# Short convolution and sums of squares taken from TensorE, and a weight ring of six smaller slots

## What was changed

The three taps of the short convolution move to ScalarE (first tap) and VectorE (two more, in f32), and the product with the gate to GpSimd. GpSimd also adds four squares to one, so that a norm takes two matmuls instead of eight, except for the very first norm. The ring has six slots of 2048 columns instead of five of 2816, and a block of down's weights is loaded in two halves of 1408 columns. Loads and stores of x, the weight copies and the taps of the long convolution are issued in smaller pieces, and layer 1's woven in projection has other places among the up projections. The core of the diff:

```diff
-NSLOT = 5
-SLOT = 2816
+NSLOT = 6
+SLOT = 2048
...
-            order += [("D", l, i, oc) for oc in range(NCH)]
+            order += [("D", l, i, oc) for oc in range(2 * NCH)]
...
-A_AFTER = [6, 7, 8, 9, 11, 12, 13, 14, 16, 18]
-CB_AFTER = 17
+A_AFTER = [6, 7, 8, 10, 11, 12, 14, 15, 16, 18]
...
-                    sp.wait_ge(s_cast[kind, l, u // 2 * 2], 16)
+                    n = CAST[kind, l, u // 2 if kind == "D" else u]
+                    sp.wait_ge(s_cast[n % NCAST], 16 * (n // NCAST + 1))
...
-                    src, n = sD[(l * 8 + u) * 128:(l * 8 + u + 1) * 128, :], 2816
+                    r = (l * 8 + u // 2) * 128
+                    src, n = sD[r:r + 128, u % 2 * 1408:u % 2 * 1408 + 1408], 1408
...
+                if n >= NCAST:
+                    pool.wait_ge(s_cast[n % NCAST], 16 * (n // NCAST))
+                pool.dma_start(out=dst, in_=src).then_inc(s_cast[n % NCAST], 16)
...
+            def add_squares(kind, n, hf):
+
+                k = SQ0[kind, n] + 4 * hf
+                m = 6 * (SUM[kind, n] - 1) + 3 * hf
+                a = var_t if kind == "n1" and n < NT else tmp[hf]
+                if kind == "n2" and hf == 0:
+
+                    l, i = n // NT, n % NT
+                    pool.wait_ge(s_s, 8 * NT if l == 1 else 4 * (NT + (i - 1 if i > 1 else 0)))
+                for c in (1, 2, 3):
+                    pool.wait_ge(s_sq, k + c + 1)
+                    if m + c > 1:
+                        pool.wait_ge(s_add, m + c - 1)
+                    nc.gpsimd.tensor_tensor(out=a[:] if c < 3 else sq[:, 3, :], in0=sq[:, 0, :] if c == 1 else a[:],
+                                            in1=sq[:, c, :], op=ALU.add).then_inc(s_add, 1)
...
+            def short_gate(gA, j):
+
+                pool.wait_ge(s_c2, 8 * gA + 2 * j + 2)
+                pool.wait_ge(s_gb, 4 * gA + j // 2 * 2 + 2)
+                i = gA % NT
+                nc.gpsimd.tensor_tensor(out=sT[:, j, i * T:(i + 1) * T], in0=tmp[j][:], in1=gbt[:, j % 2, :],
+                                        op=ALU.mult).then_inc(s_s, 1)
+
+            add_squares("n1", 1, 0)
+            add_squares("n1", 1, 1)
             for i in range(1, NT):
+                for j in range(4):
+                    short_gate(i - 1, j)
...
+                for k in range(3):
+                    if k > 0 and i + 1 < NT:
+                        add_squares("n1", i + 1, k - 1)
+                    for _ in range(FIRST[i][k]):
+                        cast(next(begun))
+                    if i == 2:
+                        load_taps(0, k)
...
+                add_squares("n2", l * NT, 0)
+                add_squares("n2", l * NT, 1)
...
-                        if i > 0 and j == (1 if l == 0 else 6):
-                            store_x(g - 1)
-                        if j == 9 and i > 0 and g + 1 < L * NT:
-                            load_x(g + 1)
+                        if i > 0 and j in ((1, 3) if l == 0 else (5, 7)):
+                            store_x(g - 1, 0 if j in (1, 5) else 1)
+                        if j in (10, 13) and i > 0 and g + 1 < L * NT:
+                            load_x(g + 1, (j - 10) // 3)
...
+                        if l == 0 and j in BESIDE[i]:
+                            if p > 0:
+                                pool.wait_ge(s_up, 2 * p)
+                            cast(next(begun))
...
+                        add_squares("n2", g + 1, 0)
+                        add_squares("n2", g + 1, 1)
...
+                    add_squares("n1", NT + g, 0)
...
+                    add_squares("n1", NT + g, 1)
...
-            def stat(kind, n, c):
...
-                pe.wait_ge(s_sq, k + 1)
-                nc.tensor.matmul(ps[:, bank, :], lhsT=ones1024[:], rhs=sq[:, k % 4, :],
-                                 start=c == 0, stop=c == NCH - 1).then_inc(s_sqc, 1)
...
+                pe.wait_ge(s_add, 6 * SUM[kind, n] + 3 * hf - 3)
+                nc.tensor.matmul(ps[:, bank, :], lhsT=ones1024[:], rhs=sq[:, 3, :], start=hf == 0,
+                                 stop=hf == 1).then_inc(s_st, 1)
...
-            def short_conv(gA, j0):
...
-                    if oc >= 3:
-                        stat("n2", g, oc - 3)
+                stat("n2", g, 0)
...
-                W = slot("D", l, i, oc)
+                W = slot("D", l, i, 2 * oc)
...
                 for fc in range(NF):
+                    if fc == 11:
+                        W = slot("D", l, i, 2 * oc + 1)
...
-                    first = 2 if i > 0 else 5
-                    if first <= u <= first + 3 and i + 1 < NT:
-                        stat("n1", i + 1, 2 * (u - first))
-                        stat("n1", i + 1, 2 * (u - first) + 1)
-                    if u == 8:
-                        short_conv(i, 0)
-                short_conv(i, 2)
+                    if u == (3 if i > 0 else 5) and i + 1 < NT:
+                        stat("n1", i + 1, 0)
+                    if u == (5 if i > 0 else 7) and i + 1 < NT:
+                        stat("n1", i + 1, 1)
...
-                for c in (5, 6, 7):
-                    stat("n2", l * NT, c)
+                stat("n2", l * NT, 1)
...
                         if i > 0 and j == 0:
-                            stat("n1", NT + g - 1, 6)
-                            stat("n1", NT + g - 1, 7)
+                            stat("n1", NT + g - 1, 1)
...
                         down(g, oc)
                         if oc == 0 and i + 1 < NT:
-                            for c in (5, 6, 7):
-                                stat("n2", g + 1, c)
+                            stat("n2", g + 1, 1)
                         if oc == 1 and i + 2 < NT:
                             ln_stats(g + 2)
-                        if oc >= 2:
-                            stat("n1", NT + g, oc - 2)
-                stat("n1", NT + l * NT + NT - 1, 6)
-                stat("n1", NT + l * NT + NT - 1, 7)
+                        if oc == 6:
+                            stat("n1", NT + g, 0)
+                stat("n1", NT + l * NT + NT - 1, 1)
...
-                    act.wait_ge(s_sqc, k - 3)
+
+                    was, m, d = SQUARE[k - 4]
+                    if was == "ln":
+                        act.wait_ge(s_lnq, 4 * m + d + 1)
+                    elif d % 4 == 3 or SUM[was, m] == 0:
+                        act.wait_ge(s_st, 2 * SUM[was, m] + d // 4 + 1)
+                    else:
+                        act.wait_ge(s_add, 6 * SUM[was, m] - 6 + d // 4 * 3 + max(d % 4, 1))
...
-                        act.wait_ge(s_cx, 4 * gA)
+                        act.wait_ge(s_s, 4 * gA - 2 + 2 * u)
...
+            def first_short(gA, j):
+
+                act.wait_ge(s_cx, 4 * gA + j + 1)
+                nc.scalar.activation(out=tmp[j][:], in_=cx[:, j, 2:2 + T], func=AF.Identity,
+                                     scale=pcol(gA // NT * PL + P_CBW + 3 * j + 2)).then_inc(s_c1, 1)
...
-                else:
-                    dve.wait_ge(s_gb, 4 * gA + 2 * u - 14)
-                    for j in (2 * u - 16, 2 * u - 15):
-                        dve.wait_ge(s_cvb, 4 * gA + j + 1)
-                        nc.vector.tensor_tensor(out=sT[:, j, i * T:(i + 1) * T], in0=ps[:, pair(gA, 9 + j // 2 * 2) + j % 2, :], in1=gbt[:, j % 2, :],
-                                                op=ALU.mult).then_inc(s_s, 1)
-                    if u == 9 and i + 1 < NT:
+                if u >= 6:
+                    short_taps(gA, u - 6)
+
+            def short_taps(gA, j):
+                l, i = gA // NT, gA % NT
+                w = l * PL + P_CBW + 3 * j
+                dve.wait_ge(s_c1, 4 * gA + j + 1)
+                for k in (1, 0):
+                    if k == 0:
+                        dve.wait_ge(s_c2, 8 * gA + 2 * j + 1)
+                    nc.vector.scalar_tensor_tensor(out=tmp[j][:], in0=cx[:, j, k:k + T], scalar=pcol(w + k), in1=tmp[j][:],
+                                                   op0=ALU.mult, op1=ALU.add).then_inc(s_c2, 1)
```

More of the change, by code:

```diff
@@ L1 @@
 import contextlib
+import itertools
 import numpy as np
@@ L42 @@
 P_CFW = 48
-PL = 180
+P_CBW = 180
+PL = 192
 P_GF = 2 * PL
@@ L102, in _prep_convs @@
                     tw[:, :, pi, :, :, s, po] = w[:, k].transpose(0, 2, 1, 3)
[L103 to L108, removed]
+    return tw.reshape(L * 128, 8192)
 def _stream():
@@ L179 @@
 NORMS = _norms()
+CASTS = [("O", 0, u) for u in range(4)] + [("U", 0, u) for u in range(NF)] + [("D", 0, u) for u in range(NCH)]
+CASTS += [("A", 1, u) for u in range(10)] + [("O", 1, u) for u in range(4)]
+CASTS += [("U", 1, u) for u in range(NF)] + [("D", 1, u) for u in range(NCH)]
+CAST = {name: n for n, name in enumerate(CASTS)}
+NCAST = 8
 CHAIN = {name: n for n, name in enumerate(NORMS)}
 SQ0 = _squares()
+SQUARE = [(kind, n, c) for kind, n in sorted(SQ0, key=lambda norm: SQ0[norm]) for c in range(4 if kind == "ln" else 8)]
+SUM = {norm: m for m, norm in enumerate(norm for norm in sorted(SQ0, key=lambda norm: SQ0[norm]) if norm[0] != "ln")}
```

(89 more changed lines are left out.)

214 lines of the change are left out of this document (89 added, 125 removed).

## What the kernel has to compute

```python
def rmsnorm(x, g):
    return x * lax.rsqrt(jnp.mean(x * x, axis=-1, keepdims=True) + EPS) * g

def token_mixer(h, ...):
    u = jnp.einsum("bsd,de->bse", h, w_in) + b_in            # 1024 -> 5 x 512
    a_val, a_gate, g_b, g_c, v_sc = jnp.split(u, ...)
    a = causal_dwconv(a_val * sigmoid(a_gate), conv_a_w) + conv_a_b   # 31 taps
    a = silu(layernorm(a, ln_a_g, ln_a_b))
    s = g_b * causal_dwconv(g_c * v_sc, conv_b_w)            # 3 taps: the short convolution
    return jnp.einsum("bse,ed->bsd", concat([a, s]), w_out)

def conv_ffn(h, ...):
    u = causal_dwconv(jnp.einsum("bsd,df->bsf", h, w_up), conv_f_w)   # 1024 -> 2 x 2816, 3 taps
    gate, val = jnp.split(u, 2)
    return jnp.einsum("bsf,fd->bsd", silu(gate) * val, w_down)

for l in range(2):
    x = x + token_mixer(rmsnorm(x, mix_norm_g[l]), ...)
    x = x + conv_ffn(rmsnorm(x, ffn_norm_g[l]), ...)
return rmsnorm(x, final_norm_g)
```

## Baseline

| what | value |
|---|---|
| median of 3 runs | 2992.69 us (2983.39 to 2993.08) |
| the profiled execution's own time | 3011.27 us |
| span in the profile (slowest core) | 3010.2 us |
| spans of the 8 cores | 2970.6 to 3010.2 us |
| TensorE busy | 2837.6 us (94%), 13188 matmuls |
| VectorE, ScalarE, GpSimd busy | 1888.7 us (63%), 1330.5 us (44%), 704.3 us (23%) |
| DMA | 165 GB/s mean |
| TensorE busy from 0 to 380 us | 340.19 us |
| TensorE busy from 500 to 1900 us | 1343.15 us of 1400 |
| TensorE busy from 2000 to 3010 us | 984.17 us of 1010 |

### Its profile

One profiled execution on the slowest core, in us unless ns is written; L12 is line 12 of the kernel. 1 busy time (PEld: TensorE's weight loads), 2 busy tenths in 40 slices (PEclk: granted clock), 3 DMA queues, 4 the chain that ended last, 5 costly groups with the idle time before them and its releaser, 6 DMA issues.

```text
span 3010.2 us, 44078 instructions; the slowest of 8 cores (2970.6 to 3010.2 us)
## 1 busy us (share of the span) xinstructions
PE 2837.6 (94%) x13188; PEld 1274.8 (42%) x13188; DVE 1888.7 (63%) x2712; ACT 1330.5 (44%) x2683; POOL 704.3 (23%) x912
## 2 busy tenths in 40 slices
PE   5999968999999999999989998799999999999998
PEld 2444433434444444444434444344444444444443
DVE  3666656575756657675664745676666758576664
ACT  2444445443444434444433433564454545454442
POOL 0000013231322213132221310142232314132231
PEclk8999979999999999999999999899999999999999
DMA  7679668585675748566574546244554646464643
GB/s 161 101 111 133 102 128 169 163 213 163 173 215 153 209 152 226 168 175 210 159 195 153 197 156 183 71 158 145 194 189 148 198 146 207 137 212 144 200 166 119
DMA packets 122324, 496.68 MB, mean 165 GB/s; under 512 B 11776, under 2 KB 11904, under 8 KB 120320
## 3 DMA queue, kind: packets, MB, share of 16 engines
q1 hardware_dynamic: 102752, 378.77, 39.3%
q0 software_dynamic: 19344, 115.09, 20.1%
HBM read 514.51 MB, written 77.99 MB: 197 GB/s over the span
## 4 chain that ended last, share of the span: by engine, by line
PE 77%; DMA 11%; DVE 5%; issue 4%; ACT 2%; POOL 0%; SPq 0%; DVEq 0%; ACTq 0%; POOLq 0%
PE ps L711 29%; PE ps L728 20%; PE ps L609 16%; PE ps L671 7%; DMA big<-sA 4%; DMA big<-sU 3%; PE ps L542 2%; DVE big L1130 2%; DMA big<-sO 2%; DMA xb<-xT 2%; PE ps L631 1%; DVE xb L1025 1%; DMA big<-tw 1%; ACT big L882 1%; DVE h L1025 1%
## 5 line engine op out<-in xcount | busy, mean ns | idle before, releaser
L711 PE MATMUL ps<-h,big 128*128 128x512 bf16 x5632 | 1260.0, 382 | 54.7 <-DMA big<-sU 24.6
L1130 DVE SCALAR_TENSOR_TENSOR big<-ps,prm_sb,big 128x511 f32<-128x511 f32 (+1 forms) x1408 | 967.8, 744 | 351.9 <-ACT big L882 350.7
L711 PEld LDWEIGHTS ps<-h,big 128*128 128x128 bf16 x5632 | 548.8, 98 | 748.0 <-issue 108.4
L609 PE MATMUL ps<-h,big 128*128 128x512 bf16 x2560 | 595.7, 387 | 37.4 <-DVE h L1025 17.2
L728 PE MATMUL ps<-big 128*128 128x512 bf16 x2816 | 628.4, 379 | 2.5 <-POOL big L449 2.5
L882 ACT ACTIVATE big<-ps,prm_sb 128x512 f32<-128x512 f32 x704 | 477.7, 684 | 1.2
L449 POOL TENSOR_TENSOR big<-big 128x512 bf16<-128x512 f32 x352 | 461.6, 1313 | 16.1 <-ACT big L887 15.6
L728 PEld LDWEIGHTS ps<-big 128*128 128x128 bf16 x2816 | 275.5, 98 | 335.5 <-issue 4.0
L609 PEld LDWEIGHTS ps<-h,big 128*128 128x128 bf16 x2560 | 253.3, 99 | 362.6 <-issue 77.4
L480 POOL TENSOR_TENSOR big<-big,fx 128x4 f32<-128x4 f32 x352 | 110.0, 312 | 1257.1 <-DVE big L1130 1256.9
L881 ACT ACTIVATE hal<-ps 128x2 f32<-128x2 f32 x704 | 121.0, 172 | 591.3 <-PE ps L711 535.2
(11 more groups left out here) (77 smaller groups left out, 1308.3 us busy)
## 6 DMA issues: line engine op xcount, KB each, us to landing
big<-sU SPq DMA_DIRECT2D x352, 512.0 KB, 3.9
big<-sD SPq DMA_DIRECT2D x128, 704.0 KB, 4.2
big<-sA SPq DMA_DIRECT2D x80, 512.0 KB, 6.4
big<-sO SPq DMA_DIRECT2D x64, 512.0 KB, 4.5
sU<-wU POOLq DMA_DIRECT2D x22, 1024.0 KB, 16.6
xb<-xT SPq DMA_DIRECT2D x9, 2048.0 KB, 30.8
xM<-xb POOLq DMA_DIRECT2D x8, 2048.0 KB, 12.6
xb<-xM POOLq DMA_DIRECT2D x8, 2048.0 KB, 11.6
```

The costliest lines, as they stand in the source:

```text
L609: mm = nc.tensor.matmul(ps[:, b + s, :], lhsT=W[:, c, s * 128:(s + 1) * 128], rhs=hb[:, c, :], start=c == 0, stop=c == NCH - 1)
L711: mm = nc.tensor.matmul(ps[:, j % 2 * 2 + s, :], lhsT=W[:, c, s * 128:(s + 1) * 128], rhs=h[1][:, c, :], start=c == 0, stop=c == NCH - 1)
L1130: nc.vector.scalar_tensor_tensor(out=a[:, s, 2 - k:T], in0=ps[:, b + s, 0:T - 2 + k], scalar=pcol(l * PL + P_CFW + 6 * j + 3 * s + k), in1 ...
```

## Timing with the edit

The edit saved 3.1% of the run time.

| | kernel before | kernel after |
|---|---|---|
| median of all runs | 2992.89 us | 2903.89 us |
| runs that are compared | 2983.39, 2992.69, 2993.08 us | 2889.20, 2896.87, 2910.92 us |
| ratio of these runs | | 0.9689, 95% interval 0.9633 to 0.9745 |
| spans of the 8 cores, profiled execution | 2970.6 to 3010.2 us | 2881.6 to 2895.8 us |

The kernel after is about 3.1% faster, which is 93 us of 2993.

The account below looks back on a forecast made before the run. The prediction took TensorE, busy in 2837.6 of 3010.2 us, as the bound. Its sum was 2992.7 - 115 (removed matmuls) + 15 (later half sums) - 5 (weight waits) = 2888 us, 8 times in 10 between 2845 and 2940.

Parts of the forecast that it names:

- 426 matmuls are worth 99 to 128 us, I take 115: On TensorE: removing 192 short convolution matmuls (46.8 us) and 234 sum-of-squares matmuls (52 to 81 us) saves 115 us.
- work taken off TensorE shortens the span nearly one for one: In the two long feed-forward stretches, TensorE idles a few per cent, so removed work shortens the span if replacements arrive in time.
- with 78 later half sums I add 15 us: Where TensorE waits in order for half sums, now ending an addition later than the squares did: 15 us added.
- 13.8 us of the waits for sums lie at the start and stay: TensorE's waits for sums are 27.7 us; the 13.8 us of them at the start were claimed to remain.
- a deeper ring answers sooner: I take off 5 us: Weight ring with six slots: waits for up and in projection weights (24.6 and 15.4 us) shrink, 5 us taken off.
- The strongest way to a slower kernel: All 78 half sums stall TensorE for an addition (99 us), weight waits double (another 40 us): 3017 us; slower had chance 0.04.

## Review

### Why the prediction was right, and where its sum was not

The forecast was 2888 us with a range of 2845 to 2940 us. The measured median is 2903.9 us, and two of the three runs compared took 2889 and 2897 us. The direction was argued and came out. That the size came out too was luck: the term for the matmuls was some 55 us too large, and the terms for late sums and for weights were off by about as much the other way.

**The main cause.** About 60 us of the 93 us gained are matmuls taken off TensorE, which bounded the kernel. With the 426 matmuls put back as idle work the kernel took 2953 us instead of 2889 to 2897 us; on one core 39 us of that lay in layer 0's and 21 us in layer 1's feed-forward stage. Most of the rest is weights that now arrive in time: with as much work on TensorE as before, layer 0's feed-forward stage was still 41 us shorter on one core, and the 34 us that TensorE had waited there for weights were gone.

**The step "426 matmuls are worth 99 to 128 us, I take 115" failed.** Put back, they cost 56 to 64 us. One of the step's two prices was 0.346 us, the busy time of the group of sums (110.8 us) over its count. The groups of TensorE overlap: before, they add up to 3027.8 us, while the engine was busy for 2837.6 us. The other price, 0.224 us, from the long and dense group of the up projection, was right: put back, the matmuls cost 0.21 us each in layer 0's stage and 0.23 us in layer 1's. The Trainium skill says in "Perfetto Trace Analysis", section "Identifying the Most-Contended Engine", that matmul busy share is not a good measure of how close a kernel is to roofline, because pipelined matmuls look smaller in the trace. No run here measures that distance; what the trace shows is the overlap above.

**The step "work taken off TensorE shortens the span nearly one for one" failed in the first stage.** There 138 matmuls went, 31 us at 0.224 us, and putting them back cost 1.7 us. From 120 to 320 us, by its counts of matmuls (928, 806 and 900 on one core, 180, 162 and 180 to a tile), a tile took about 38.8 us before, 40.2 us after, and 40.0 us with the matmuls put back. TensorE waited instead for h, the normed input of the in projection, which VectorE makes at the end of each tile. VectorE's multiplications for h slowed from 743 ns to a mean of 862 ns, single ones to 1.72 us, because GpSimd's new products ran beside them, and TensorE's waits for h rose from 17.2 to 35.2 us. With the first stage's products on VectorE instead, each of these multiplications took at most 0.75 us there, a tile took about 36.1 us, and the whole kernel 2870 us. On one core the first stage then took 328.6 us instead of 350.7 us: 14.6 us less idle time of TensorE, and 7.5 us less busy time at a granted clock of 0.99 instead of 0.96. No term of the sum held this cost.

**The step "with 78 later half sums I add 15 us" was not borne out.** Of the 78 half sums four waited for an addition, 12.2 us together, and the waits for all sums of squares of the norms went from 27.7 us to 22.2 us. A later sum may still have made h later: with the products on VectorE, TensorE waited 13.6 us for h in the first stage, where it had waited 7.7 us before; no run separates this.

**The step that 13.8 us of the waits for sums lie at the start and stay failed.** That wait was for the squares of the second tile of x, whose load the kernel before held back until a weight block had landed. The change starts the load at once, and the wait is gone. With the loads and stores of x, the weight copies and the taps issued as in the kernel before, a sum waited 13.7 us again on one core, and the first stage took 367.8 us there, with the 138 matmuls still gone: 15.2 us more than in the kernel after and more than the 361.9 us of the kernel before. So the 9.3 us that the first stage gained on that core came at its start; in its middle the tiles got no shorter.

**The step "a deeper ring answers sooner: I take off 5 us" had the right sign and was much too small.** Waits for up's and in projection's weights were 40.0 us on the slowest core and fell to nothing. The ring alone, put into the kernel before, gained 20 to 27 us and shortened layer 0's feed-forward stage by 34.3 us on one core. The ring alone, put back in the kernel after, cost at most 7 to 15 us, which isn't clear of the spread of the runs. So in the kernel after something else does most of the ring's work as well. The smaller and earlier transfers of x, the weight copies and the taps are one part of it: with these alone put back the kernel lost 35 to 67 us, of which waits for weights were 5 to 16 us, depending on the core, and the first stage 15 us on one core and 30 us, at a granted clock of 0.87, on another.

**The strongest way to a slower kernel,** that every half sum stalls TensorE for a whole addition and that waits for weights double, did not occur: the waits for additions were 12.2 us, not 99 us, and the waits for weights zero.

What stays open: with the ring and all these transfers put back as before, layer 0's waits for weights were 18.4 us on one core, not the 34.2 us of before. The short convolution's weights, which no longer pass through the ring, or the new places of the woven in projection may account for that, but neither was run. The run with the products on VectorE also shortens GpSimd's list, so by its time it doesn't separate the slowed multiplications from a later start of GpSimd's additions; the length of the multiplications themselves (60.4 us before that move, 44.2 us after it, 43.6 us in the kernel before) points to the first.

### What to carry to other kernels

Price a removed matmul by a long dense group (busy over count), or by what the engine's own busy time would lose, and never by the busy time of scattered single matmuls. Take the price stage by stage: a stage in which another engine makes the next tile's operand may give the time back, as the first stage did here. Before work goes to GpSimd, look at which VectorE operations it will run beside, and whether they read two tensors from SBUF.

### What the runs showed of the hardware

A VectorE multiplication of 128x512 with both tensors in SBUF took 0.69 us each in a run of three and 1.29 us each in another beside two GpSimd products; its longest instance was 1.72 us, against 0.75 us at most in the kernel before. Operations with one tensor in PSUM kept 744 ns in both kernels, with GpSimd busy for 704 us in one and 1100 us in the other. A GpSimd addition of two 128x512 tensors, at least one of them bf16, took 1.15 to 1.17 us in the mean. The f32 product of the long convolution's norm took 1.27 us; the gate's product, of an f32 and a bf16 tensor, took 1.16 us in the median, 1.27 us in the mean and 1.64 us at most.
